# Opening of layer 0 in six groups of 2, 2, 4, 4, 2 and 2 k tiles, the two middle ones with weight rows of 2 KB

## The chip, the cores and the metric

The kernel runs on one core of one Trainium2 chip. The metric is the device time of one execution in microseconds (us); of several executions the median counts.

## The reference

Two layers of a mixer block work on 256 latent tokens and 256 context tokens of width 2048. What this text is about is the beginning of the first layer:

```python
c_act = jax.nn.silu(c)
cc_act = jax.nn.silu(c_ctx)
...
h, gate = modulate(x, norm_g, (c_act @ w_ada + b_ada)[:, None, :])
hc, gate_c = modulate(xc, norm_g, cc_act @ w_ada + b_ada)
u = h @ w_in
uc = hc @ (w_in[:, :OFF_MEM_END] if last else w_in)
```

`modulate` splits its last argument in shift, scale and gate (2048 columns of `w_ada` each) and returns `rmsnorm(x, g) * (1 + scale) + shift`. `c` and `c_ctx` are single vectors, so `c_act @ w_ada` and `cc_act @ w_ada` read a matrix of 2048 x 6144 floats for two rows of output. Behind it stand the branches of the layer (convolution, a recurrent unit, attention), an output projection, the second layer and a last norm, none of which is touched here.

## The kernel before, in words

The width 2048 is held as 16 k tiles of 128 channels on the partitions, with 512 tokens along the free dimension. A product in full precision is made of three matmuls in a faster format: h_hi with w_hi, h_lo with w_hi and h_hi with w_lo. ScalarE (ACT) rounds a weight block to w_hi (`hi`, L1050), VectorE (DVE) makes w_lo as the difference (`lo`, L1410), and likewise for h (`modulate` on both engines, L1486, L1104 and L1492). The three matmuls of a product in the opening are L754, L755 and L756.

The opening of layer 0 makes the first seven column blocks of `u` side by side in seven PSUM banks, k tile by k tile, because a k tile of h is known only when its shift and scale are. It runs in groups of k tiles. For each group the kernel

- loads the columns of `w_ada` that belong to the group, first those of scale, then those of shift, as loads of 1 MB each (`ada0`, item "ada0"; two of each kind for a group of two k tiles). I count these loads through the opening as A0, A1, ... A31; a group of two k tiles has four of them;
- loads the weights of the seven blocks for two k tiles at a time, as a "chunk" of 896 KB (c0 to c7);
- multiplies the `w_ada` loads on TensorE (PE) with `c_act` and `cc_act` (`ada0_mm`, L703, four matmuls for a load, which the trace shows as eight records), copies the sums (`ada0_rows`, L1064), transposes them (`ada0_tp`, L711) and lets VectorE finish shift and scale (`ada0_out`, L1422 to L1432);
- then modulates and multiplies: 14 products for each two k tiles, which are called steps.

So that PE has work while the loads come, the matmuls of later groups stand between the products of an earlier one. The place is set by `beside(g)`, in steps of group g:

```python
def ada0(c):
    return [("ada0", kind, c, g) for kind in (SCL, SHIFT) for g in range(2 * SPAN[c])]
...
def beside(g):
    tp = OPEN[0] * CK * SPAN[g] - 8
    late = ada0(g + 1)[2 * SPAN[g + 1]:] if g + 1 < GROUPS else []
    ahead = ada0(g + 2)[:2 * SPAN[g + 2]] if g + 2 < GROUPS else []
    return tp, {tp - 2: late, tp + 5: ahead}
```

For a group of 14 steps that is: behind step 4 the shift loads of the next group, behind step 6 its transposes, behind step 11 the scale loads of the group after it. PE runs in program order, so a matmul of L703 whose load has not landed holds up every product behind it.

All loads are issued in one order by SyncE (SP, L602), which `stream()` writes out:

```python
first, chunks = ada0(g), [("chunk", c) for c in group_chunks(g)]
early = len(first) - SPAN[g]
s += first[:early] + chunks[:1] + first[early:] + chunks[1:]
```

The `w_ada` loads take six buffers in turn (three of `raw`, then `glu`, `kv` and `bd`, which have their own use only later), the chunks two halves of `qreg`. SP waits before a load until its buffer has been used: six loads earlier by L703, or two chunks earlier by `lo` of the chunk's second part (L1410). A load of `w_ada` for a group of n k tiles has rows of n times 128 floats (L586 to L590), that is 1 KB for two k tiles and 2 KB for four.

Behind the opening stand the remaining blocks, one after the other, with the matmuls of L826 to L828.

Of the kernel before, what the change touches and what calls it, by code (L numbers as in the profile page):

```python
# [64 lines left out]
CK = 2  # L65
CHUNKS = DT // CK
FRONT = 4
SPAN = (1, 1, 1, 1, 1, 1, 1, 1)
GROUPS = len(SPAN)
XPART = 2  # L70
FINAL = (2, 4, 4, 4, 2)
# [72 lines left out]
def ada0(c):  # L144

    return [("ada0", kind, c, g) for kind in (SCL, SHIFT) for g in range(2 * SPAN[c])]

# [14 lines left out]
def group_chunks(g):  # L162
    return range(sum(SPAN[:g]), sum(SPAN[:g + 1]))


def group_k(g):
    return CK * sum(SPAN[:g]), CK * SPAN[g]

# [6 lines left out]
# [5 lines that stand above are left out]
# [1784 lines left out]
```

## Time and profile before

| | |
|---|---|
| median of 3 runs | 1247.51 us (1247.17 to 1247.54) |
| the profiled execution | 1247.64 us, its span 1245.7 us |
| PE busy | 1203.5 us, 97% of the span |
| DVE, ACT busy | 827.3 us (66%), 555.5 us (45%) |
| first matmul of the block behind the opening (L826) | 152.68 us after the start |

PE is TensorE's matmuls and PEld its weight loads, DVE is VectorE, ACT is ScalarE, SPq is SyncE's queue of DMA issues. The time of an execution is longer than the span of its records by 1.94 us, which lies around the program. A timeline row gives the start, the duration, the engine, the line and, in brackets, how long the engine had stood idle before it and what released it. In a row of stretches the granted clock of TensorE is 1.00 at 2.4 GHz and 0.50 at 1.2 GHz.

### The profile page before, as it was taken

Reading aid. Unit: us, or ns where it says so; the run is one execution under the profiler, and the core shown is the slowest. Engines: PE = TensorE matmul, PEld = TensorE weight load, DVE = VectorE, ACT = ScalarE, POOL = GpSimd, SP = SyncE. Lnnn points to the kernel's source line nnn. Section 1 sums busy time; section 2 is a strip of 40 time slices with the busy share of each in tenths; the row PEclk is TensorE's granted clock in tenths of the full one; section 3 lists DMA queues with packets and bytes.
Section 4 is the critical chain, followed back from the end, with each engine's and each line's share of the span. In section 5 each row is a group of like instructions: output and inputs, shape, how many; then the busy total and the mean of one; then the engine's idle time right before and its main releaser. Section 6 shows DMA issues by size and latency. Waiting matters only on the chain.

```text
span 1245.7 us, 16857 instructions
## 1 busy us (share of the span) xinstructions
PE 1203.5 (97%) x6790; PEld 971.9 (78%) x6790; DVE 827.3 (66%) x1268; ACT 555.5 (45%) x873; POOL 10.2 (1%) x13
## 2 busy tenths in 40 slices
PE   2899999999999999999999999999999999999996
PEld 1556777667778777886888887988978988899995
DVE  5444546767666677663787877695899977647554
ACT  5222446652224433464342222354865445475542
POOL 0000100000000000000000001000000000000000
PEclk9999999999999999999999999999999999999998
DMA  9999856556753354211549776343332634325542
GB/s 334 350 349 348 251 208 240 203 207 248 270 218 127 140 187 185 75 68 68 177 158 344 259 286 229 109 145 134 138 106 77 223 133 149 132 102 199 177 170 68
DMA packets 80893, 236.34 MB, mean 190 GB/s; under 512 B 9392, under 2 KB 54192, under 8 KB 59440
## 3 DMA queue, kind: packets, MB, share of 16 engines
q1 hardware_dynamic: 80816, 235.27, 53.5%
q8 instruction: 53, 0.87, 0.3%
q14 instruction: 24, 0.20, 0.1%
HBM read 230.54 MB, written 2.10 MB: 187 GB/s over the span
## 4 chain that ended last, share of the span: by engine, by line
PE 84%; DVE 5%; SPq 4%; DMA 4%; ACT 2%; issue 1%; DVEq 0%; ACTq 0%
PE psum_block L826 21%; PE psum_block L828 21%; PE psum_block L827 21%; SPq L602 3%; PE psum_ada L656 3%; DMA raw<-in_w_ada 2%; PE psum_scores L908 1%; PE psum_scores L895 1%; DVE w_lo L1410 1%; PE psum_scores L928 1%; DVE Y L1691 1%; PE psum_ada L703 1%; DMA glu<-in_w_ada 1%; DMA bd<-in_w_ada 1%; PE psum_misc L955 1%; PE psum_scores L858 1%
## 5 line engine op out<-in xcount | busy, mean ns | idle before, releaser
L826 PE MATMUL psum_block<-h_hi,w_hi 128*128 128x256 f32 (+1 forms) x1648 | 562.4, 341 | 0.6 <-DVE h_lo L1402 0.3
L828 PE MATMUL psum_block<-h_hi,w_lo 128*128 128x256 f32 (+1 forms) x1648 | 553.3, 336 | 0.0
L827 PE MATMUL psum_block<-h_lo,w_hi 128*128 128x256 f32 (+1 forms) x1648 | 553.2, 336 | 0.0
L1410 DVE TENSOR_TENSOR w_lo<-raw,w_hi 128x1024 fp32r<-128x1024 f32 x210 | 254.7, 1223 | 287.7 <-ACT w_hi L1050 287.4
L1050 ACT ACTIVATE w_hi<-raw 128x1024 fp32r<-128x1024 f32 x210 | 220.2, 1057 | 419.5 <-PE psum_block L828 380.0
L826 PEld LDWEIGHTS psum_block<-h_hi,w_hi 128*128 128x128 f32 x1648 | 312.7, 190 | 53.4 <-issue 17.6
L827 PEld LDWEIGHTS psum_block<-h_lo,w_hi 128*128 128x128 f32 x1648 | 312.9, 190 | 33.6 <-issue 2.6
L828 PEld LDWEIGHTS psum_block<-h_hi,w_lo 128*128 128x128 f32 x1648 | 312.7, 190 | 32.4
L1691 DVE SCALAR_TENSOR_TENSOR Y<-glu,small,Y 128x512 f32<-128x512 f32 (+1 forms) x240 | 130.4, 612 | 0.0
L1217 ACT ACTIVATE T<-psum_scores,stats 128x512 f32<-128x512 f32 (+1 forms) x48 | 28.9, 615 | 46.5 <-DVE stats L1739 46.5
L1104 ACT ACTIVATE h_hi<-T,ada 128x256 fp32r<-128x256 f32 x64 | 28.5, 501 | 41.6 <-DVE T L1486 41.6
L1410 DVE TENSOR_TENSOR w_lo<-qreg,w_hi 128x1024 fp32r<-128x1024 f32 (+1 forms) x16 | 17.5, 1092 | 33.4 <-ACT w_hi L1050 32.3
L656 PE MATMUL psum_ada<-raw,cstat 128*32 128x512 f32 x320 | 38.5, 598 | 1.1 <-DVE ada L1475 1.1
L1444 DVE SCALAR_TENSOR_TENSOR kv<-raw,cstat,kv 128x2048 f32<-128x2048 f32 x15 | 35.2, 2344 | 1.1 <-DMA raw<-in_w_ada 1.0
L1223 ACT ACTIVATE T<-T,stats 128x512 f32<-128x512 f32 (+1 forms) x48 | 27.4, 640 | 13.6 <-DVE stats L1749 13.6
L1648 DVE SCALAR_TENSOR_TENSOR Y<-qreg,small,Y 128x512 f32<-128x512 f32 x48 | 32.5, 746 | 0.0
L1050 ACT ACTIVATE w_hi<-qreg 128x1024 fp32r<-128x1024 f32 (+1 forms) x16 | 15.1, 945 | 33.8 <-DMA qreg<-in_w_blocks 33.8
L1079 ACT ACTIVATE T<-Y 128x512 f32<-128x512 f32 (+1 forms) x46 | 24.4, 544 | 10.8 <-DVE Y L1614 8.6
L1492 DVE SCALAR_TENSOR_TENSOR h_lo<-T,ada,h_hi 128x256 fp32r<-128x256 f32 x64 | 27.8, 480 | 1.3 <-ACT h_hi L1104 1.3
L1486 DVE SCALAR_TENSOR_TENSOR T<-Y,A,tbuf 128x256 f32<-128x256 f32 x64 | 27.6, 481 | 0.6
L1456 DVE SCALAR_TENSOR_TENSOR qreg<-glu,cstat,qreg 128x2048 f32<-128x2048 f32 x12 | 27.6, 2345 | 0.0
L1467 DVE TENSOR_TENSOR T<-T 128x512 f32<-128x512 f32 (+1 forms) x42 | 25.1, 598 | 2.8 <-ACT T L1079 1.3
(222 smaller groups left out, 1215.0 us busy)
## 6 DMA issues: line engine op xcount, KB each, us to landing
raw<-in_w_blocks SPq DMA_DIRECT2D x105, 1024.0 KB, 4.8
raw<-in_w_ada SPq DMA_DIRECT2D x75, 1024.0 KB, 7.1
glu<-in_w_ada SPq DMA_DIRECT2D x11, 1024.0 KB, 8.1
qreg<-in_w_blocks SPq DMA_DIRECT2D x8, 896.0 KB, 11.6
kv<-in_w_ada SPq DMA_DIRECT2D x5, 1024.0 KB, 12.0
bd<-in_w_ada SPq DMA_DIRECT2D x5, 1024.0 KB, 11.9
Y<-in_xT SPq DMA_DIRECT2D x8, 512.0 KB, 8.0
T<-in_xT SPq DMA_DIRECT2D x16, 256.0 KB, 5.8
```

The costliest lines, as they stand in the source:

```text
L602: sp.dma_start(dst, src).then_inc(C.sem(f"raw{SLOT[i]}"), 16)
L656: last = mm(psA[32 * j:32 * j + 32, :], cstat[:, c_at(k):c_at(k) + 32], w[:, j * TOK:(j + 1) * TOK], start=(k == 0), stop=(k == DT - 1), t ...
L826: mm(ps[:, cols], hi, hh[:, k, t], start=(at == 0), stop=False)
L827: mm(ps[:, cols], hi, hl[:, k, t], start=False, stop=False)
L828: last = mm(ps[:, cols], lo, hh[:, k, t], start=False, stop=(at == DT - 1))
L1050: fn(wh[:, u % 4, 0:cols.stop - cols.start], raw_of(item)[:, cols], ACT.Copy).then_inc(*C.up("hi", u))
L1104: fn(hh[:, k, tokens(i)], T[:, k % 2, tokens(i)], ACT.Identity, bias=ada[:, l, i, SHIFT * DT + k:SHIFT * DT + k + 1]).then_inc(*C.up("h_hi ...
L1217: fn(T[:, g, k0:TOK], psS[:, g, k0:TOK], ACT.Exp, scale=SCALE, bias=st[:, 1, g:g + 1], accum_out=st[:, 2, g:g + 1]).then_inc(*C.up("att_ex ...
L1410: V.tensor_tensor(wl[:, u % 4, 0:n], raw_of(item)[:, cols], wh[:, u % 4, 0:n].bitcast(F32), ALU.subtract).then_inc(*C.up("lo", u))
L1444: stt(acc, w, cstat[:, c_at(k):c_at(k) + 1], acc, ALU.mult, ALU.add).then_inc(*C.up("gate_acc", k))
L1648: stt(out, x, lcw[:, c, k:k + 1], out, ALU.mult, ALU.add).then_inc(*C.up("taps", l, t, d))
L1691: stt(out, x, dwh[:, c:c + 1], out, ALU.mult, ALU.add).then_inc(*C.up("conv", l, t, k))
```

## The change

`SPAN` counts the chunks of each group. Eight groups of one chunk become six, the third and fourth of two chunks.

```diff
-SPAN = (1, 1, 1, 1, 1, 1, 1, 1)
+SPAN = (1, 1, 2, 2, 1, 1)
 GROUPS = len(SPAN)
```

The loads A8 to A23, those of the two middle groups, have the same 1 MB each but rows of 2 KB in place of 1 KB. The other loads and all chunks keep their rows. The products, their number and the number of `w_ada` matmuls stay; two of the eight rounds of copy, transposes and sums fall away, since a round now serves four k tiles in the middle.

The order moves too. On SP's queue, from the second small load on (`later_in`, L604), with each row's shape as partitions x rows x floats:

```order
 L604 DMA small<-in_small 128x888
-L602 DMA raw<-in_w_ada 128x8x256 x2
-L602 DMA glu<-in_w_ada 128x8x256
-L602 DMA kv<-in_w_ada 128x8x256
+L602 DMA raw<-in_w_ada 128x8x256
+L602 DMA raw<-in_w_ada 128x4x512
+L602 DMA glu<-in_w_ada 128x4x512
+L602 DMA kv<-in_w_ada 128x4x512
+L602 DMA bd<-in_w_ada 128x4x512
+L602 DMA raw<-in_w_ada 128x4x512 x2
 L602 DMA qreg<-in_w_blocks 128x7x256
-L602 DMA bd<-in_w_ada 128x8x256
```

The first row behind the small load begins with A7 in both. Before, chunk c2 (`qreg`) came behind A10; now it comes behind A13, followed by A14 and A15, then c3, then A16 to A21.

On PE, in group 0 behind its step 11, where the scale loads of group 2 are multiplied:

```order
 L703 MATMUL psum_ada<-raw,cstat 32x512 x4
 L703 MATMUL psum_ada<-glu,cstat 32x512 x4
+L703 MATMUL psum_ada<-kv,cstat 32x512 x4
+L703 MATMUL psum_ada<-bd,cstat 32x512 x4
 L754 MATMUL psum_scores<-h_hi,w_hi 128x512
 L755 MATMUL psum_scores<-h_lo,w_hi 128x512
```

Where PE used A8 and A9 it now uses A8 to A11 before the next product.

On PE, in group 1 behind its step 4, where the shift loads of group 2 are multiplied:

```order
 L755 MATMUL psum_block<-h_lo,w_hi 128x512
 L756 MATMUL psum_block<-h_hi,w_lo 128x512
-L703 MATMUL psum_ada<-kv,cstat 32x512 x4
-L703 MATMUL psum_ada<-bd,cstat 32x512 x4
+L703 MATMUL psum_ada<-raw,cstat 32x512 x12
+L703 MATMUL psum_ada<-glu,cstat 32x512 x4
 L754 MATMUL psum_block<-h_hi,w_hi 128x512
 L755 MATMUL psum_block<-h_lo,w_hi 128x512
```

Where PE used A10 and A11 (`kv` and `bd`) it now uses A12 to A15. Behind step 11 of group 1 it uses A16 to A19, where it used A12 and A13. Then group 2 runs 18 products without a `w_ada` matmul, where before every group of 14 had four of them.

## Rows read from the trace of the kernel before

**Rows 1.** The page's head and its part 1, the busiest engine.

```profile
span 1245.7 us, 16857 instructions
PE 1203.5 (97%) x6790; PEld 971.9 (78%) x6790; DVE 827.3 (66%) x1268; ACT 555.5 (45%) x873; POOL 10.2 (1%) x13
```

**Rows 2.** Busy time by stretch of 10 us; the last three: clock, DMA share, GB/s.

```profile
50.00:60.00 10.00, 10.00 (x54) 6.88 (x53) 5.11 (x17) 3.51 (x6) 0.00 (x0) 1.00 1.10 348
...
190.00:200.00 10.00, 10.00 (x53) 6.88 (x52) 6.56 (x10) 4.51 (x7) 0.00 (x0) 1.00 0.44 140
```

**Rows 3.** Timeline of PE in the opening: start, duration, line, count, idle before.

```profile
47.27 1.07 PE L703 MATMUL psum_ada<-raw,cstat 128*32 128x512 f32 x8 [1.21 <-DMA raw<-in_w_ada]
...
53.75 1.06 PE L703 MATMUL psum_ada<-raw,cstat 128*32 128x512 f32 x8
...
55.60 0.50 PE L754 MATMUL psum_scores<-h_hi,w_hi 128*128 128x512 f32 x1
...
60.63 1.06 PE L703 MATMUL psum_ada<-kv,cstat 128*32 128x512 f32 x8
61.96 1.06 PE L703 MATMUL psum_ada<-bd,cstat 128*32 128x512 f32 x8 [0.27 <-DMA bd<-in_w_ada]
62.95 0.50 PE L754 MATMUL psum_block<-h_hi,w_hi 128*128 128x512 f32 x1
...
63.76 0.40 PE L754 MATMUL psum_scores<-h_hi,w_hi 128*128 128x512 f32 x1
...
64.45 0.60 PE L711 MATMUL psum_ada<-rounded,T 128*128 128x128 f32 x4
64.80 0.48 PE L754 MATMUL psum_scores<-h_hi,w_hi 128*128 128x512 f32 x1
...
68.09 0.39 PE L756 MATMUL psum_scores<-h_hi,w_lo 128*128 128x512 f32 x1
68.41 1.92 PE L703 MATMUL psum_ada<-raw,cstat 128*32 128x512 f32 x16
70.26 0.50 PE L754 MATMUL psum_scores<-h_hi,w_hi 128*128 128x512 f32 x1
...
76.83 1.06 PE L703 MATMUL psum_ada<-glu,cstat 128*32 128x512 f32 x8 [0.48 <-DMA glu<-in_w_ada]
...
120.80 1.06 PE L703 MATMUL psum_ada<-glu,cstat 128*32 128x512 f32 x8 [0.24 <-DMA glu<-in_w_ada]
```

**Rows 4.** Chain that ended last: the first block matmul behind the opening.

```profile
152.68 0.23 PE psum_block L826
```

**Rows 5.** Timeline of SP's queue: the issue of A7 and A8.

```profile
36.27 3.30 SPq L602 DMA_DIRECT2D raw<-in_w_ada  x2
```

**Rows 6.** DMA issues: the loads of 8 KB rows, last column us to landing.

```profile
raw<-in_w_blocks SPq DMA_DIRECT2D x105, 1024.0 KB, 4.8
```

**Rows 7.** Two loads of 2 KB rows: packets by size, then stretches of 2 us.

```profile
DMA packets 1057, 2.11 MB, mean 192 GB/s; under 512 B 32, under 2 KB 32, under 8 KB 1056
```

**Rows 8.** Stretches while 2 KB rows (808 on) and 4 KB rows (11) are read.

```profile
808.00:810.00 2.00, 2.00 (x16) 1.89 (x15) 1.50 (x4) 1.45 (x4) 0.00 (x0) 1.00 1.00 386
810.00:812.00 2.00, 2.00 (x19) 2.00 (x19) 1.90 (x2) 0.03 (x1) 0.00 (x0) 1.00 1.05 400
...
11.00:12.00 1.00, 0.00 (x0) 0.00 (x0) 0.90 (x2) 0.87 (x3) 0.00 (x0) 1.00 1.05 430
```

**Rows 9.** Timeline of PE ahead of the first product.

```profile
33.57 1.06 PE L703 MATMUL psum_ada<-kv,cstat 128*32 128x512 f32 x8 [0.57 <-DMA kv<-in_w_ada]
36.54 1.94 PE L703 MATMUL psum_ada<-bd,cstat 128*32 128x512 f32 x8 [1.91 <-DMA bd<-in_w_ada]
```

**Rows 10.** Stretches of 1 us there; third number from the end is the clock.

```profile
36.00:37.00 1.00, 0.46 (x4) 0.20 (x8) 1.00 (x4) 1.00 (x3) 0.00 (x0) 0.60 1.09 348
...
39.00:40.00 1.00, 1.00 (x6) 1.00 (x5) 0.00 (x0) 0.00 (x0) 0.00 (x0) 0.70 1.10 350
```

**Rows 11.** Timeline of DVE: from the sums of group 2 to its last w_lo.

```profile
65.08 0.29 DVE L1422 TENSOR_REDUCE tiny<-psum_ada 128x4 f32<-128x32 f32 x2 [3.84 <-PE psum_ada L711]
...
69.48 0.96 DVE L1410 TENSOR_TENSOR w_lo<-qreg,w_hi 128x768 fp32r<-128x768 f32 x1
```

## The prediction, made before the change was run

> **What bounds the kernel now.** The page's head comes first: PE is busy 97% of the span [rows 1], so a microsecond that PE loses or wins anywhere is a microsecond of the whole. Then the stretches of 10 us: in the opening the DMA engines move 348 GB/s without a break, at a DMA share of 1.10, and behind it the rate falls to 140 GB/s while PE stays busy for all of its 10 us [rows 2]. So the DMA counts only in the opening, and what the opening ends late or early goes through to the end. The opening ends when the first matmul of L826 starts, at 152.68 us [rows 4].
>
> The timeline of PE then tells how the two share the opening. Once a group PE waits for the last shift load: 1.21 us for A7 at 47.27, 0.27 us for A11 at 61.96, 0.48 us at 76.83 and 0.24 us at 120.80 [rows 3]. From A7 to A11 are four loads of `w_ada` and chunk c2: 4 x 1.049 MB and 0.918 MB at 348 GB/s are 12.06 + 2.64 = 14.70 us, and the rows are 14.69 us apart. So the DMA sets the pace, but PE is only 0.2 to 0.5 us a group quicker. A faster DMA has little to give: the waits behind A7. A load that comes late for its place has much to take, because PE has almost nothing to catch up with.
>
> **The change part by part.** *The rate of 2 KB rows.* The opening before reads only rows of 1 KB, 3.01 us a load. Elsewhere two loads of 2 KB rows follow each other (1,024 of the 1,057 packets lie between 2 and 8 KB) [rows 7], and while they run the core reads 386 and then 400 GB/s [rows 8]. The first of these holds some of the start, so I take 400: 2.62 us a load. Bounds: 348 GB/s, no gain; and 430 GB/s, the stretch with rows of 4 KB [rows 8]: 2.44 us.
>
> The Trainium skill ("DMA: Bandwidth & Descriptors", Why small descriptors are slow) puts a fixed cost of about three cycles on each packet beside its beats of 32 bytes. By that a row of 2 KB takes 67 cycles and two of 1 KB take 70, so an estimate from that page of the Trainium skill is 348 x 70/67 = 364 GB/s, 2.88 us a load, and the sum below would come out at +9.4 us in place of +6.2. The rows at 386 and 400 speak for more than three cycles, and I go by them.
>
> *When the loads land.* Everything ahead of A7 is as before, so A7 is there at 47.27 us. A8 to A19 then land in SP's new order, with c2 behind A13 and c3 behind A15, at 2.62 us a load and 2.64 us a chunk: A11 at 57.75, A13 at 63.0, A14 at 68.2, A15 at 70.9, A16 at 76.1, A17 at 78.8, A18 at 81.4, A19 at 84.0. SP keeps ahead: A7 was issued at 36.27 [rows 5] and landed 11 us later because loads stood ahead of it, while one that meets no queue lands in 4.8 us [rows 6]. A buffer is free in time when it has been used 4.8 us before such a landing; the latest cases, A18 and A19, wait for A12 and A13, used by 65.6 (next part), so they could land at 70.4.
>
> *What PE does meanwhile.* It reaches step 11 of group 0 at 53.75 as before [rows 3]. A load's matmuls take 0.93 us (two in 1.85 us, 53.75 to 55.60). Now it needs A8 to A11: three are there and done at 56.5, A11 lands at 57.75, a wait of 1.2 us, and the next product starts 1.0 us later (as 61.96 to 62.95), at 58.8. Seven products to step 4 of group 1 take 5.03 us (55.60 to 60.63): 63.8. A12 and A13 are there and done at 65.6. A14 lands at 68.2, a wait of 2.6 us, A15 at 70.9, a wait of 1.8 us; next product 71.9. To step 11 it is 5.46 us (62.95 to 68.41): 77.4. Then A17, A18 and A19 cost waits of 0.4, 1.7 and 1.7 us, and the next product, step 12 of group 1, starts at 85.0. Six waits, 9.4 us. Before, that product started at 70.26.
>
> *From there to the end.* Before it took 152.68 - 70.26 = 82.42 us. Taken off:
> - the waits that follow there, four, the first 0.48 us and the last 0.24 us: about 1.2;
> - A14 to A19, which are done already: 6 x 0.93 = 5.6;
> - two rounds of transposes: 0.35 us each (64.45 to 64.80) and 0.12 us in the products behind, where three matmuls take 0.81 us (62.95 to 63.76) in place of 0.69 (63.76 to 64.45): 0.9;
> - four interruptions of the products, five in place of nine: each has these 0.12 us behind it, and 0.09 us ahead of it (the last matmul begins at 68.09, a next one would follow after 0.23, L703 starts at 68.41): 0.8.
>
> That leaves 73.9 us, and the opening ends at 85.0 + 73.9 = 158.9 us, **6.2 us later**. The sums of four k tiles instead of two are VectorE's and lie under products, as their predecessors do.
>
> *Does PE wait again?* In group 2 it needs A20 to A23 after 20 products, at 98.8 us. They land, with c4 between them, by 97.1. c4 waits for `lo` of c2, which ends 6.0 us behind the transposes (64.45 to 69.48 + 0.96) [rows 3, 11], so at 79.4, long before the queue reaches it. The cover is 1.7 us. A24 and A25, with c5 ahead of them, land by 105.8 and are needed at 108.4. A27 stands behind c6, which waits in the same way until about 110; it lands by 118 and is needed at 124. So from 85.0 on PE runs through, and the DMA idles at times.
>
> *The clock.* Before the first product, with single loads of 0.93 us between waits of 0.57 and 1.91 us [rows 9], the granted clock fell to its lower level, 1.2 GHz, and came back at about 39.7 us, some 3.3 us later [rows 10]. From 77 to 85 us PE will do much the same: four loads with waits of 0.4, 1.7 and 1.7 us. If the clock falls there and the products from 85.0 on run 3.3 us at half speed, that costs 1.65 us; if not, nothing. (A fall at 68 us would be swallowed by the waits that follow.) I take half, 0.8 us.
>
> **The sum.** +6.2 + 0.8 = +7.0 us on the profiled execution's 1247.64, which is 1254.6; that execution lies 0.13 us above the median of the runs, so against it **1254.5**. At 430 GB/s A19 lands 2.2 us sooner: +4.0 without the clock, 1251.5. At 348 GB/s it lands 4.7 us later: with the clock +12.5, 1260.
>
> **The rivals.** A measurement of this kernel tells 0.2%, 2.5 us, from no change.
>
> *Faster: the rate is all that counts.* The DMA is what the opening waits for, 16 of its loads become 13% quicker, and PE's new order costs nothing. Then the waits behind A7 (1.5 us), the transposes and the interruptions (1.7 us) fall away: -3.2 us, 1244.3. For it speaks the unbroken 348 GB/s [rows 2]. Against it stands the order: PE needs A15 seven products after A11, where it needed only A11 before. The point where it turns is a next product at 78.8 instead of 85.0, thus A19 at 77.8: 12 loads in 77.8 - 47.27 - 5.28 = 25.2 us, 2.10 us each, 498 GB/s. No row comes near. 4%.
>
> The Trainium skill ("Perfetto Trace Analysis", DMA Optimizations) says that transfers under 2 KB pay much overhead each and that batching them is the first thing to do where DMA bounds. That is this rival's case; the trace bears out the overhead, 348 against 400 GB/s, but not that rate is what PE would then wait for.
>
> *Within 0.2%.* Less than +2.5 us needs A19 at 80.3, 2.31 us a load or 453 GB/s, and no fall of the clock; or a PE that gains more from its long groups than I took off. About 1249. 8%.
>
> *Much slower because the rows bring little.* `w_ada` has longer strides than the weights whose 2 KB rows I read the rate from. If the loads stay between 348 GB/s and the middle to 400 (374 GB/s, 2.80 us), A19 lands between 86.2 and 88.7: +8.4 without the clock to +12.5 with it, about 1258. 12%.
>
> *A second stall.* If A23 misses its place in group 2 (cover 1.7 us) or c4 keeps SP so long that the DMA runs dry, two to four us come on top: about 1257.5. 8%.
>
> *The forecast*, stalls at A11, A14 and A15, A17 to A19 and none behind: 1251 to 1257. 68%.
>
> The range is 1251.0 to 1258.8: below lie the first two rivals, above the worst rates. Slower by over 0.2% (above 1250.0) is the forecast and the last two rivals, 0.88; within 0.2% 0.08; faster 0.04.
>
> **What would show it.** In the trace after, the DMA rate from 47 to 80 us near 400 GB/s; waits of PE on `w_ada` loads of 1 to 3 us each at about 57, 68, 71, 79, 81 and 84 us and hardly one behind; L703 missing between 86 and 98 us with the DMA below its rate towards the end of group 2; the clock at its lower level somewhere between 68 and 88 us; the first L826 at about 159.7 us, and all behind it shifted by the same. I am wrong if PE reaches step 12 of group 1 before 80 us, if a wait of more than 1 us stands behind 86 us, or if the blocks behind the opening take another time than before.

## The result, and the profile after

The change made the kernel slower: a median of 1254.18 us (1253.35 to 1256.50, four runs) against 1247.50 us (1247.17 to 1247.54), a ratio of 1.0055 with a 95% interval of 1.0042 to 1.0067. The profiled execution took 1253.71 us with a span of 1251.9 us, 6.2 us more than that of [rows 1].

The page's head and part 1 of the kernel after, as in [rows 1]:

```profile
span 1251.9 us, 16819 instructions
PE 1204.3 (96%) x6782; PEld 972.9 (78%) x6782; DVE 825.2 (66%) x1252; ACT 554.1 (44%) x871; POOL 10.2 (1%) x13
```

PE's busy time has grown by 0.8 us, the span by 6.2: what was lost is standing still. The timeline of PE shows where. Start, duration, line, count, and in brackets the idle time ahead, as in [rows 3]:

```profile
47.10 1.07 PE L703 MATMUL psum_ada<-raw,cstat 128*32 128x512 f32 x8 [1.68 <-DMA raw<-in_w_ada]
...
53.55 1.07 PE L703 MATMUL psum_ada<-raw,cstat 128*32 128x512 f32 x8
...
57.98 1.06 PE L703 MATMUL psum_ada<-bd,cstat 128*32 128x512 f32 x8 [1.65 <-DMA bd<-in_w_ada]
63.96 1.92 PE L703 MATMUL psum_ada<-raw,cstat 128*32 128x512 f32 x16
68.75 1.51 PE L703 MATMUL psum_ada<-raw,cstat 128*32 128x512 f32 x8 [2.87 <-DMA raw<-in_w_ada]
71.47 1.94 PE L703 MATMUL psum_ada<-glu,cstat 128*32 128x512 f32 x8 [1.22 <-DMA glu<-in_w_ada]
73.34 0.80 PE L754 MATMUL psum_block<-h_hi,w_hi 128*128 128x512 f32 x1
...
76.07 0.60 PE L711 MATMUL psum_ada<-rounded,T 128*128 128x128 f32 x4
...
80.02 1.07 PE L703 MATMUL psum_ada<-kv,cstat 128*32 128x512 f32 x8
80.90 1.04 PE L703 MATMUL psum_ada<-bd,cstat 128*32 128x512 f32 x8
82.28 1.07 PE L703 MATMUL psum_ada<-raw,cstat 128*32 128x512 f32 x8 [0.33 <-DMA raw<-in_w_ada]
84.95 1.07 PE L703 MATMUL psum_ada<-raw,cstat 128*32 128x512 f32 x8 [1.61 <-DMA raw<-in_w_ada]
85.95 0.50 PE L754 MATMUL psum_scores<-h_hi,w_hi 128*128 128x512 f32 x1
```

The rows behind 47.10 are A8, A11, A12 with A13, A14, A15, A16, A17, A18 and A19. Behind A7 (47.10) five of them carry a wait, 7.7 us in all, at the double groups' loads, and no later row of the opening does. The product at 85.95 is step 12 of group 1, which started at 70.26 in [rows 3].

The chain of work that ended last has the first matmul behind the opening at 158.40 us, 5.72 us later than [rows 4]:

```profile
158.40 0.23 PE psum_block L826
```

Stretches of 1 us in the opening; the last three numbers are clock, DMA share and GB/s, as in [rows 2, 8, 10]:

```profile
57.00:58.00 1.00, 0.02 (x3) 0.02 (x4) 0.00 (x0) 0.00 (x0) 0.00 (x0) 1.00 1.04 383
...
62.00:63.00 1.00, 1.00 (x6) 0.81 (x6) 0.00 (x0) 0.00 (x0) 0.00 (x0) 1.00 1.09 352
...
69.00:70.00 1.00, 1.00 (x8) 0.00 (x0) 0.00 (x0) 0.00 (x0) 0.00 (x0) 0.62 1.08 377
...
75.00:76.00 1.00, 1.00 (x3) 0.68 (x3) 0.00 (x0) 0.00 (x0) 0.00 (x0) 0.50 1.04 385
76.00:77.00 1.00, 1.00 (x8) 0.84 (x7) 0.29 (x2) 0.00 (x0) 0.00 (x0) 0.97 1.04 383
```

The DMA works without a break here too until about 107 us, at 383 to 391 GB/s where only rows of 2 KB are read and at about 352 where a chunk's rows of 1 KB pass; from 110 to 111 us, near the end of group 2, it stands still. The clock stood at its lower level from about 69.2 to 76.1 us, after the wait of 2.87 us ahead of A14. The product at 73.34 shows it: its first matmul takes 0.80 us in the row, that at 85.95 0.50. From A15 to the transposes it took 4.60 us (71.47 to 76.07), in [rows 3] 2.49 (61.96 to 64.45): 2.1 us of slow work.

The whole is 6.2 us longer, the opening 5.7. Far behind the opening this execution has one wait that the one before has not:

```profile
336.97 1.06 PE L656 MATMUL psum_ada<-raw,cstat 128*32 128x512 f32 x8 [0.68 <-DMA raw<-in_w_ada]
```

Behind it PE is 6.6 us later than before. About 0.3 us comes back near 970 us, where before PE waited 0.27 us for a w_lo of DVE and now it does not.

### The profile page after: what moved, and what is told of

It reads as the page before. It is cut to its first block, busy times and chain, and to the rows that moved or that the text cites. A ratio compares the mean times of both kernels' runs of the same rounds, so it can differ in the third digit from the quotient of the medians.

```text
span 1251.9 us, 16819 instructions
## 1 busy us (share of the span) xinstructions
PE 1204.3 (96%) x6782; PEld 972.9 (78%) x6782; DVE 825.2 (66%) x1252; ACT 554.1 (44%) x871; POOL 10.2 (1%) x13
## 4 chain that ended last, share of the span: by engine, by line
PE 89%; DMA 4%; SPq 3%; DVE 2%; ACT 2%; issue 0%; DVEq 0%; ACTq 0%
PE psum_block L826 22%; PE psum_block L827 22%; PE psum_block L828 22%; DMA raw<-in_w_ada 4%; PE psum_ada L656 3%; SPq L602 2%; PE psum_ada L703 1%; PE psum_scores L908 1%; PE psum_scores L895 1%; PE psum_scores L858 1%; PE psum_scores L928 1%; PE psum_scores L754 1%; PE psum_scores L756 1%; PE psum_scores L755 1%; PE psum_misc L955 1%; PE psum_block L955 1%
```

## The experiments

The theory under test, called the order theory in the expectations: PE waits because a group of four k tiles needs all eight loads before its first product, and the rate of the loads only softens that. The rivals are the rows (2 KB rows harm by themselves, or their rate is all that counts) and the clock. The end of the opening is always the start of the first block matmul behind it in the timeline of PE, 152.52 us before and 158.23 after.

### The changed order with rows of 1 KB

```diff
+                    if n > CK:
+                        src = io["w_mid"][kind, c - 2, g].rearrange("j p c -> p j c")
+                        cols = CK * P
                     dst = dst.rearrange("p (j c) -> p j c", c=cols)
```

> The changed order with rows of 1 KB in all loads: A8 to A23 are read from a copy of the same columns whose runs are 1 KB, so groups, order and sums are those of the change and only the rows are as before. Order theory (PE waits because a group of four k tiles needs eight loads before its first product; the rate of the loads only softens that): A19 lands at 47.1 + 12 x 3.01 + 5.3 = 88.5 us where the change has it at 84.95, so the opening ends 3.5 us later still and the whole is 1257 to 1258.5, some 10 us above before. Rival (the rows of 2 KB are what harms, in the engines' queues or at the strides of w_ada; the grouping is harmless): with 1 KB rows the time goes back to 1247 to 1249. Second rival (only the lower clock costs): 1253 to 1255, as the waits are the same in kind.

Measured: 1259.09 us, ratio to before 1.0096 (1.0082 to 1.0110), 4.9 us above the change and 11.5 above before. (`w_mid` is a copy of the same columns, laid out ahead of the launch.) The timeline of PE of this kernel, at A18, A19 and the first block behind the opening:

```profile
86.01 1.07 PE L706 MATMUL psum_ada<-raw,cstat 128*32 128x512 f32 x8 [0.52 <-DMA raw<-in_w_mid]
89.03 1.07 PE L706 MATMUL psum_ada<-raw,cstat 128*32 128x512 f32 x8 [1.95 <-DMA raw<-in_w_mid]
...
163.92 0.39 PE L829 MATMUL psum_block<-h_hi,w_hi 128*128 128x512 f32 x1
```

A19 lands 4.1 us later than with 2 KB rows, the opening ends 5.7 us later. The rest is the clock, in stretches of the same kernel:

```profile
75.00:80.00 5.00, 5.00 (x19) 3.10 (x12) 0.00 (x0) 0.60 (x1) 0.00 (x0) 0.50 1.10 349
90.00:100.00 10.00, 10.00 (x41) 8.11 (x38) 1.04 (x2) 1.91 (x2) 0.00 (x0) 0.83 1.10 348
```

From 90 to 100 us PE runs with a mean clock of 0.83: a third of the stretch at the lower level, behind the last wait, where nothing swallows it. At full clock that is 1.7 us less. So the rows of 2 KB do not harm, they win back 5 of 11.5 us; the grouping is what costs. The time lies 0.6 us above the expected range, which had no second fall of the clock in it.

### Rows of 2 KB, eight groups

```diff
-                    dst = dst.rearrange("p (j c) -> p j c", c=cols)
+                    if 2 <= c < 6:
+                        src = io["w_mid"][kind, c - 2, g].rearrange("j p c -> p j c")
+                        dst = dst.rearrange("p (j c) -> p j c", c=2 * cols)
+                    else:
+                        dst = dst.rearrange("p (j c) -> p j c", c=cols)
```

> The other part alone: eight groups of two k tiles in the order of before, with A8 to A23 in rows of 2 KB, read from a copy of the same columns laid out for it. Order theory: the waits of PE behind A7 (0.27, 0.48, 0.27, 0.20, 0.24 us, 1.5 us in all) go, since the loads run 0.3 us ahead with each; nothing else moves, 1245.8 to 1246.3, 1.2 to 1.7 us below before. Rival (rate is what the opening waits for): 16 loads of 0.35 us each, 5 us and more, below 1243. Rival (2 KB rows harm): above 1248.

`w_mid` is here a copy in which a partition's runs are 2 KB and lie next to each other.

Measured: 1245.02 us, ratio 0.9980 (0.9971 to 0.9989), 2.6 us below before: the right sign and far from the 5 us of the rate, but nearly twice what the waits in brackets came to (1.5 us). The distance from one group's transposes to the next tells why. In the timeline of PE of this kernel:

```profile
80.07 0.60 PE L715 MATMUL psum_ada<-rounded,T 128*128 128x128 f32 x4
...
94.29 0.60 PE L715 MATMUL psum_ada<-rounded,T 128*128 128x128 f32 x4
...
108.50 0.60 PE L715 MATMUL psum_ada<-rounded,T 128*128 128x128 f32 x4
```

and in that of the kernel before:

```profile
94.01 0.60 PE L711 MATMUL psum_ada<-rounded,T 128*128 128x128 f32 x4
...
108.66 0.60 PE L711 MATMUL psum_ada<-rounded,T 128*128 128x128 f32 x4
```

A group takes 14.21 us where PE never waits. Before, the six distances from 49.77 to 137.77 us are 14.48 to 14.87 us, 2.7 us more in all: a wait costs its bracket and some 0.2 us beside it. The idle time of a row starts at the modelled end of the load's matmuls ahead of it, 1.07 us after their start, while those of the next load can follow after 0.88 (80.02 and 80.90 in the rows of the change).

The traced execution took 1246.71 us, the longest of eleven, and won only 0.9 us. In it the clock stood at its lower level from about 48.8 to 52.2 us, with no wait behind it to swallow the slow work:

```profile
49.00:50.00 1.00, 1.00 (x4) 0.80 (x3) 0.00 (x0) 0.30 (x1) 0.00 (x0) 0.50 1.06 389
```

```profile
55.60 1.07 PE L707 MATMUL psum_ada<-raw,cstat 128*32 128x512 f32 x8
...
151.67 0.39 PE L830 MATMUL psum_block<-h_hi,w_hi 128*128 128x512 f32 x1
```

So step 11 of group 0 ends 1.85 us later than before (55.60 against 53.75; 0.3 us of it were there at A7), and from there to the end of the opening it takes 96.07 us against 98.77, 2.70 less. Whether such falls also make the spread of the eleven runs (1243.53 to 1246.71 us) is not shown.

These rows lie close together, while those of the change stand 24 KB apart in `w_ada`. Both are read at much the same rate, 385 GB/s here from 70 to 80 us and 383 to 391 in the change.

### Later use of the second double group's scale loads

```diff
-    return tp, {tp - 2: late, tp + 5: ahead}
+    steps = {tp - 2: late, tp + 5: ahead}
+    if g == 1:
+        steps[tp + 5] = []
+    if g == 2:
+        steps[6] = ada0(3)[:2 * SPAN[3]]
+    return tp, steps
```

> The change with one line more: the scale loads of the second double group (A16 to A19) are multiplied behind step 6 of group 2 in place of step 11 of group 1, where PE has 18 products without a load. Order theory: PE no longer waits at A17 to A19; step 12 of group 1 starts at about 80.2 in place of 85.95, and four loads of 0.93 us and an interruption come later instead, so 5.7 - 3.9 = 1.8 us are won, 1252.2 (up to 2.6 us more in an execution in which the clock holds, because the slow products near 72 to 76 us no longer lie ahead of a wait). Rival (the last landing, A19, sets the end wherever it is used): no change, 1254. Rival (the buffers of A16 to A19 are held longer, so A20 to A23 come late): a wait of some us at step 18 of group 2 and 1254 or more.

Measured: 1251.49 us, ratio to before 1.0028 (1.0016 to 1.0039), 2.7 us less than the change, where 1.8 were expected. Timeline of PE of this kernel, at A15, A16 and A17, A18 and A19, and behind the opening:

```profile
72.00 1.93 PE L708 MATMUL psum_ada<-glu,cstat 128*32 128x512 f32 x8 [1.74 <-DMA glu<-in_w_ada]
...
87.43 1.07 PE L708 MATMUL psum_ada<-kv,cstat 128*32 128x512 f32 x8
88.31 1.04 PE L708 MATMUL psum_ada<-bd,cstat 128*32 128x512 f32 x8
89.17 1.90 PE L708 MATMUL psum_ada<-raw,cstat 128*32 128x512 f32 x16
...
157.17 0.39 PE L831 MATMUL psum_block<-h_hi,w_hi 128*128 128x512 f32 x1
```

A15 is as late as in the change, PE waits for no load behind it, and the opening ends 1.1 us sooner in this execution, the longest of the seven. So the place of use decides and not the landing alone. Part of what was won goes to the slow clock behind A15, which the waits had covered.

### The waits filled with matmuls of zero weights

```diff
+            def idle(n):
+                for _ in range(n):
+                    mm(pB[0][:, 0:3 * P], zero[:, :], rounded[:, :, :].rearrange("p m k -> p (m k)"), start=False, stop=False)
...
                             for item in steps.get(step, []):
+                                idle({('ada0', 0, 2, 2): 12, ('ada0', 0, 2, 3): 7, ('ada0', 1, 3, 2): 6, ('ada0', 1, 3, 3): 7}.get(item, 0))
                                 ada0_mm(*item[1:])
```

> The change with matmuls of zero weights (they add zero to a bank) in the waits ahead of A14 (12 of them), A15 (7), A18 (6) and A19 (7), 0.16 us each, so that PE does not stand still there. The granted clock should hold at 1.00 from 60 to 90 us. Order theory: A19 lands at the same 84.95, so step 12 of group 1 starts at 86 us as in the change and the time is the same within 0.5 us, 1253.5 to 1254.5, with a smaller spread from run to run. Rival (the lower clock near 69 to 76 us is what costs): 2.6 to 3.3 us less, about 1251.

Measured: 1253.62 us (1252.96 to 1254.15), ratio to before 1.0048 (1.0035 to 1.0061), 0.6 us from the change, within the spread of either. The stretch from 60 to 90 us, first of this kernel, then of the change:

```profile
60.00:90.00 30.00, 27.74 (x155) 17.15 (x154) 11.60 (x28) 7.60 (x13) 0.00 (x0) 1.00 1.06 378
```

```profile
60.00:90.00 30.00, 23.97 (x125) 13.01 (x124) 11.69 (x28) 7.59 (x13) 0.00 (x0) 0.89 1.06 378
```

The clock held at 1.00 instead of 0.89, with the same 378 GB/s, and the opening ends within 0.6 us of where it did. The rows of this kernel at A17, at A19 and behind the opening:

```profile
80.11 1.07 PE L704 MATMUL psum_ada<-bd,cstat 128*32 128x512 f32 x8 [0.50 <-DMA bd<-in_w_ada]
...
85.50 1.06 PE L704 MATMUL psum_ada<-raw,cstat 128*32 128x512 f32 x8 [0.22 <-DMA raw<-in_w_ada]
...
158.79 0.39 PE L832 MATMUL psum_block<-h_hi,w_hi 128*128 128x512 f32 x1
```

What the full clock wins, PE spends waiting: it now waits for A17 too, and A19, used 0.55 us later than in the change, ends the opening 0.56 us later. So the clock's fall between 69 and 76 us is not what the change lost.

### Both: later use, and the waits filled

The edit is that of the two kernels above together, with the zero matmuls ahead of A14 and A15 alone.

> The change with both: A16 to A19 used behind step 6 of group 2, and matmuls of zero weights in the waits ahead of A14 (12) and A15 (7). Order theory, with the clock now priced by the trace of the change (half speed from 69.4 to 76.0 us, where the products after A15 lost 2.6 us that no later wait hides any more): the clock holds, step 12 of group 1 starts near 78 us, and the opening ends about 4.5 us before that of the change, 1249 to 1249.8; still above before, by the waits at A11, A14 and A15. Rival (the clock costs nothing that counts): as with the later scale loads alone, 1251.5.

Measured: 1249.76 us, ratio to before 1.0016 (1.0007 to 1.0025): 4.4 us less than the change, where 4.5 were expected. Now the clock counts: with the waits behind it gone, holding it is worth another 1.7 us beside the later use alone. One row was not foreseen, at A25:

```profile
107.39 1.06 PE L709 MATMUL psum_ada<-raw,cstat 128*32 128x512 f32 x8 [0.89 <-DMA raw<-in_w_ada]
...
155.23 0.39 PE L837 MATMUL psum_block<-h_hi,w_hi 128*128 128x512 f32 x1
```

It costs 1.07 us: 105.44 to 107.39 us from A24 to A25, in place of 0.88. The buffers of A16 to A19 are free later here, but no load was held up by that: from 80 to 107 us the DMA moves 368 GB/s, and 369 in the change. PE has come nearer to the loads (it uses A24 at 105.44 us, in the change at 109.50).

### One double group

```diff
-SPAN = (1, 1, 2, 2, 1, 1)
+SPAN = (1, 1, 2, 1, 1, 1, 1)
```

> Only the first double group, seven groups of 2, 2, 4, 2, 2, 2 and 2 k tiles. Order theory: the waits at A11, A14 and A15 stay (about 5.5 us in the rows), A17 costs about 1.5 us in place of 2 at A17 to A19, PE is at step 12 of group 1 at about 81 us with four loads, one round and two interruptions fewer ahead of it than before had at 70.26: 82.4 - 3.7 - 0.5 - 0.4 - 5 x 0.46 = 75.5, the opening ends at about 156.6, 1251 to 1251.8. Rival (each double group costs its own set of waits, so one costs half of two): 1250.8. Rival (the two middle groups cost only where they follow each other, at A17 to A19): 1248 to 1249.

Measured: 1252.56 us, ratio to before 1.0039 (1.0025 to 1.0052). The profiled execution took 1251.41 us. Its timeline of PE at A14, A15 and behind the opening:

```profile
68.87 1.94 PE L703 MATMUL psum_ada<-raw,cstat 128*32 128x512 f32 x8 [2.83 <-DMA raw<-in_w_ada]
71.58 1.94 PE L703 MATMUL psum_ada<-glu,cstat 128*32 128x512 f32 x8 [0.77 <-DMA glu<-in_w_ada]
...
156.83 0.39 PE L826 MATMUL psum_block<-h_hi,w_hi 128*128 128x512 f32 x1
```

The opening ends where it was expected (156.6), though by another way: no wait at A11 and A17, and slow products in their place, since the clock stood at its lower level from about 47.8 to 51.2 and from 68.3 to 75.1 us. The median lies 0.8 us above the expected range; two of the five executions lie in it, and what sets the others back was not traced. The first double group alone brings most of the loss, 4.8 us above the runs of before beside it, where the change lies 6.7 above its own; the second adds 1.9.

### All loads of the opening in long rows, eight groups

```diff
-                    src = io["w_blocks"][0:OPEN[0], :, item[1] * CK * P:(item[1] + 1) * CK * P].rearrange("b p c -> p b c")
-                    dst = dst[:, 0:OPEN[0] * CK * P].rearrange("p (b c) -> p b c", b=OPEN[0])
+                    src = io["w_chunk"][item[1]]
+                    dst = dst[:, 0:OPEN[0] * CK * P]
...
-                    src = io["w_ada"][0, g * rows:(g + 1) * rows, at0:at0 + cols].rearrange("(j p) c -> p j c", p=P)
-                    dst = dst.rearrange("p (j c) -> p j c", c=cols)
+                    src = io["w_open"][kind, c, g]
```

`w_open` and `w_chunk` hold the same weights, laid out ahead of the launch as `w_blocks` already is.

> Eight groups in the order of before, all of A0 to A31 read from a copy laid out so that a partition's 8 KB stand together, and all chunks likewise with 7 KB. Theory (a faster load pays where PE waits for it, ahead of the first product and once a group): at 425 to 430 GB/s a load takes 2.45 us, so the five loads and the chunk ahead of A5 bring the first product forward by about 3.3 us, and the seven waits of about 0.46 us a group and 1.2 us at A7 go: 7 to 8 us less, about 1240, and PE alone sets the pace from A7 on. Rival (rate is all, the opening is as long as its 41 MB take): 32 loads of 0.56 us and 8 chunks of 0.5 us, 22 us less, 1226. Rival (the rows of 2 KB had it all): 1245.

Measured: 1239.66 us (1239.06 to 1240.23), ratio 0.9936 (0.9924 to 0.9949), 8.1 us below before and 14.5 below the change. A stretch of 10 us, and PE's first product and first block behind the opening in the timeline:

```profile
50.00:60.00 10.00, 10.00 (x53) 6.85 (x54) 2.24 (x11) 1.66 (x2) 0.00 (x0) 1.00 1.01 422
```

```profile
35.47 0.40 PE L753 MATMUL psum_block<-h_hi,w_hi 128*128 128x512 f32 x1
...
144.14 0.39 PE L825 MATMUL psum_block<-h_hi,w_hi 128*128 128x512 f32 x1
```

The loads run at 422 GB/s. The opening from its first product to its end takes 108.7 us without a wait for a load, and the first product comes sooner (it was at 40.10 us before). Faster loads pay 4.6 us ahead of the first product and 3.8 behind it, and no more. 32 loads and 8 chunks that are a fifth quicker do not make 22 us, since from the first product on PE sets the pace.

## Why the prediction was right, and where its steps missed

The forecast was 1254.5 us, the measured median is 1254.18. The mechanism held: the loss is PE's waits at the loads of the double groups, and the order with 1 KB rows, the later use and the single double group each moved the time the way that mechanism asks, within 0.8 us of what was expected. Not every step held.

**The rate.** Taken: 400 GB/s for 2 KB rows. Measured: 383 to 391, and 352 beside chunks, which the sum had. A19 was forecast at 84.0 and used at 84.95. The Trainium skill ("DMA: Bandwidth & Descriptors", Why small descriptors are slow) puts about three cycles on each packet, from which the prediction's estimate was 364 GB/s. The trace's 383 to 391 lie between that estimate and the 400 taken, and the measurement decides: a row of 1 KB costs more here than three cycles explain. (By the prediction's own steps that estimate gives +9.3 us, not +9.4.)

**The waits.** Forecast: 1.2, 2.6, 1.8, 0.4, 1.7 and 1.7 us at A11, A14, A15, A17, A18 and A19, 9.4 us. Measured: 1.65, 2.87, 1.22, none, 0.33 and 1.61, 7.7 us. The first two are within 0.5 us; those at A15 and behind were shorter because PE itself was late, by the clock. Step 12 of group 1 started at 85.95, forecast 85.0.

**From there to the end.** Forecast 73.9 us, measured 158.40 - 85.95 = 72.45. The term that was mis-sized is that of the waits taken off, 1.2 us by four brackets. The second experiment prices a wait at its bracket and some 0.2 us, and there was a fifth, at A31, in a row without a bracket (its pair of loads took 2.15 us to the next product in place of 1.85). By the distances of the groups the five cost 2.3 us. This is 1.1 of the 1.45 us; the rest was not traced.

**The clock.** The step failed in its place. It was to fall between 77 and 85 us and was put at half of 1.65 us; it fell at about 69.2 us, where the prediction itself said that the waits behind would swallow it, and they did: filling the waits kept the clock up and changed the time by 0.6 us. That a fall behind the last wait does cost it is shown by the order with 1 KB rows, at about 1.7 us.

**No second stall.** A20 to A25 were there in time, as forecast; from 85.95 on no row of L703 carries a wait. "All behind it shifted by the same" held to half a microsecond: the wait of 0.68 us at 337 us came on top, and 0.3 us went off near 970 us.

That the sum came out within 0.3 us is in part luck, because the misses went both ways. For the profiled execution it was 1254.6 against 1253.71 us: +1.0 for the rate, -1.5 for the stretch to the end of the opening, -0.8 for a clock that cost nothing, and +0.5 behind the opening.

Of the rivals, "the rate is all that counts" is refuted as a reason for a faster kernel: 2 KB rows without the grouping gave 2.6 us and long rows for all gave 8.1, where the rate alone would have made 5 and 22. "The rows bring little" is refuted by the rate: 383 to 391 GB/s, with the strides of `w_ada` or without them. What the Trainium skill says ("Perfetto Trace Analysis", DMA Optimizations), that transfers under 2 KB pay overhead and that batching them comes first where DMA bounds, agrees with those two runs, 0.9980 and 0.9936. It fails for the change because the batches were made by asking for more loads before the next product.

## What to carry to other kernels

Longer rows are worth their rate only where someone waits for the load, and larger groups cost their delay where they make the next piece of work need more loads at once; set the two sums side by side, landing times against times of use. Where the DMA and the engine run at nearly the same pace, the engine has no reserve from which a bunched need could be paid. If rows are too short, lay the data out so that they are long, and leave the order of use alone.

## What the runs showed of the hardware that was not expected

A wait's bracket in the timeline understates what it costs when it is short: 0.20 to 0.48 us in the rows, 0.42 to 0.66 us in the distance of the groups, so the distance between like events is the better measure. A fall of TensorE's clock may cost nothing or all of its slow work, by what follows it: the 2.1 us between 71 and 76 us vanished in the waits of the change, and holding the clock there was worth 0.6 us, within the spread of the runs, with these waits and 1.7 without them. And the rate of loads rose with the row: 348 GB/s at 1 KB, 383 to 391 at 2 KB, about 422 at 7 and 8 KB. One fixed cost for each row would fit all three: from 348 at 1 KB and 422 at 8 KB alone it gives 387 at 2 KB, an estimate from these two rates.
